# Expert weights of a mixture-of-experts layer: what one 2 MB transfer holds

**Profile.** How to read it: one execution, slowest core, us unless ns; L and a number is a source line. 1 busy time by engine, 2 the same in 40 slices (tenths; PEclk the granted TensorE clock), 3 DMA queues, 4 the chain that set the end, 5 groups by cost and what they waited for, 6 DMA issues and landing times.

```text
span 1256.5 us, 15710 instructions
## 1 busy us (share of the span) xinstructions
PE 1206.8 (96%) x6465; PEld 619.6 (49%) x6465; DVE 364.2 (29%) x743; ACT 179.0 (14%) x435; POOL 57.4 (5%) x138
## 2 busy tenths in 40 slices
PE   8999999999999999989999999998989898989997
PEld 7857888855434434343454343442434343434344
DVE  3165445534221322211212212130312222121334
ACT  3135304111101001010101110101101010101103
POOL 5211000100000000000000000000000000000001
PEclk9999999999999999997999999998999999999999
DMA  9937712598999999999999999999999999999971
GB/s 347 295 140 253 293 68 70 216 424 344 414 425 425 426 427 428 428 427 429 400 428 399 429 426 429 427 427 428 429 427 429 428 428 429 428 428 421 421 306 37
DMA packets 57131, 461.19 MB, mean 367 GB/s; under 512 B 5730, under 2 KB 7051, under 8 KB 27634
## 3 DMA queue, kind: packets, MB, share of 16 engines
q1 hardware_dynamic: 51584, 445.17, 85.2%
q0 software_dynamic: 3280, 10.75, 2.6%
q10 hardware_dynamic: 2210, 4.43, 1.1%
HBM read 454.41 MB, written 6.39 MB: 367 GB/s over the span
## 4 chain that ended last, share of the span: by engine, by line
PE 74%; DMA 24%; DVE 1%; issue 0%; ACT 0%; SPq 0%; ACTq 0%; POOLq 0%; POOL 0%
PE bank L1227 29%; DMA arena<-in_w_gate_dram 14%; PE bank L767 9%; PE bank L1265 8%; DMA arena<-in_w_up_dram 5%; PE bank L1317 5%; DMA arena<-in_w_down_dram 4%; PE bank L819 3%; PE bank L1115 2%; PE bank L748 2%; PE bank L1364 1%; PE bank L1243 1%; PE bank L808 1%; PE bank L961 1%; PE bank L985 1%; PE bank L1381 1%
## 5 line engine op out<-in xcount | busy, mean ns | idle before, releaser
L1227 PE MATMUL bank<-arena 128*64 128x512 f32 x2336 | 512.9, 595 | 6.1 <-DMA arena<-in_w_up_dram 3.0
L1227 PEld LDWEIGHTS bank<-arena 128*64 128x64 f32 x2336 | 167.7, 137 | 334.2 <-issue 332.2
L1265 PE MATMUL bank<-arena 128*64 128x512 f32 x720 | 167.1, 618 | 28.5 <-DMA arena<-in_w_gate_dram 28.5
L1265 PEld LDWEIGHTS bank<-arena 128*64 128x64 f32 x720 | 55.9, 142 | 127.2 <-issue 127.0
L767 PE MATMUL bank<-arena 128*128 128x264 f32 x512 | 116.6, 389 | 0.0
L2173 DVE TENSOR_TENSOR arena<-bank,arena 128x264 f32<-128x264 f32 x112 | 48.5, 433 | 204.5 <-PE bank L1317 203.5
L767 PEld LDWEIGHTS bank<-arena 128*128 128x128 f32 x512 | 97.2, 191 | 17.1 <-issue 0.2
L2155 DVE COPY arena<-bank 128x512 f32<-128x512 f32 x16 | 19.8, 1240 | 222.4 <-PE bank L1227 222.4
L2127 DVE TENSOR_SCALAR arena<-bank 128x512 f32<-128x512 f32 x32 | 20.7, 687 | 175.9 <-PE bank L1227 164.8
L1317 PE MATMUL bank<-arena 128*128 128x264 f32 x256 | 68.1, 411 | 0.4 <-ACT arena L1647 0.4
L1631 ACT ACTIVATE arena<-arena 128x1024 f32<-128x1024 f32 x16 | 16.9, 1056 | 349.1 <-DVE arena L2117 349.1
(11 more groups left out here) (268 smaller groups left out, 807.7 us busy)
## 6 DMA issues: line engine op xcount, KB each, us to landing
arena<-in_w_gate_dram SPq DMA_DIRECT2D x52, 2048.0 KB, 22.6
arena<-in_w_up_dram SPq DMA_DIRECT2D x52, 2048.0 KB, 23.6
arena<-in_w_down_dram SPq DMA_DIRECT2D x52, 2048.0 KB, 22.1
arena<-in_w_in_dram SPq DMA_DIRECT2D x13, 2048.0 KB, 13.1
arena<-in_w_gate_dram SPq DMA_DIRECT2D x24, 1024.0 KB, 22.3
arena<-in_w_up_dram SPq DMA_DIRECT2D x24, 1024.0 KB, 12.4
arena<-in_w_down_dram SPq DMA_DIRECT2D x22, 1024.0 KB, 14.4
out_dram<-arena POOLq DMA_DIRECT2D x9, 512.0 KB, 7.3
```

The lines of the kernel that those rows point to most:

```text
L1227: ins = pe.matmul(out[c][hp(one), :], src[:, k * P + CAP * one:k * P + CAP * one + CAP], w[one][:, j, halves(c)], start=(first and k == 0) ...
L1265: ins = pe.matmul(GATE[c][hp(one), :], xT_e[:, k * P + CAP * one:k * P + CAP * one + CAP], w[one][:, j, halves(c)], start=(k == 0), stop=F ...
```

**Starting point.**

| | before |
|---|---|
| median of 3 runs (lowest to highest) | 1255.45 us (1254.96 to 1261.91) |
| profiled execution: time, span | 1258.3 us, 1256.5 us |
| PE busy, share of the span | 1206.8 us, 96% |
| PE weight loads busy | 619.6 us, 49% |
| DVE, ACT, POOL busy | 364.2, 179.0, 57.4 us |
| DMA: moved, mean rate over the span | 461.19 MB, 367 GB/s |
| DMA packets, of them under 8 KB | 57131, 27634 |

**Reference program.**

```python
logits = xt @ w_router + b_router
top_v, top_i = lax.top_k(logits, 4)          # 4 of 32 experts for each token
top_w = jax.nn.softmax(top_v, axis=-1)
...
def expert_block(args):                      # w_gate, w_up, w_down: (32, 1024, 1024) float32
    xb, e = args
    gate = jnp.minimum(xb @ w_gate[e] + b_gate[e], 7.0)
    up = jnp.clip(xb @ w_up[e] + b_up[e], -7.0, 7.0)
    act = (up + 1.0) * gate * jax.nn.sigmoid(1.702 * gate)
    return act @ w_down[e] + b_down[e]
```

**Change tried.** From the third pair on, each 2 MB transfer holds the 256 rows that one step needs of both experts of the pair. In each partition that is two runs of 8 KB in HBM, one per expert, where it was one run of 16 KB of one expert. Places, sizes and the number of transfers stay. PE waits for one transfer at the start of each step, and counts the place as used at the end of each step.

```diff
             def load_twin(at_, e):
 
-                sp.dma_start(twin[at_ % (RING // 2)], parts_4[at_ // 4 % 3][e + 2 * (at_ // 12) + at_ % 2, at_ // 2 % 2])\
-                  .then_inc(s_twin[at_ % (RING // 2)], 16)
+                n, m, g = at_ // NGRAN, at_ // 4 % 3, at_ % 4
+                both = parts_4[m][bass.ds(e + 2 * n, 2), g // 2, :, 2 * (g % 2):2 * (g % 2) + 2]
+                sp.dma_start(twin[at_ % (RING // 2)].rearrange("p (o j) n -> p o j n", o=2),
+                             both.rearrange("o p j n -> p o j n")).then_inc(s_twin[at_ % (RING // 2)], 16)
...
                         if twins:
-                            at_ = NGRAN * n + 4 * m + g // 2 * 2 + one
-                            pe.wait_ge(s_twin[at_ % (RING // 2)], i0 * (16 * 2 * NGRAN // RING) - 48 + 16 * (at_ // (RING // 2) + 1))
-                            yield twin[at_ % (RING // 2)][:, 2 * (g % 2):2 * (g % 2) + 2]
+                            at_ = NGRAN * n + 4 * m + g
+                            if one == 0:
+                                pe.wait_ge(s_twin[at_ % (RING // 2)], i0 * (16 * 2 * NGRAN // RING) - 48 + 16 * (at_ // (RING // 2) + 1))
+                            yield twin[at_ % (RING // 2)][:, 2 * one:2 * one + 2]
...
-                                    if j == 1 and c == 1 and not (g == 3 and one == 1) and (g % 2 or not twins):
+                                    if j == 1 and c == 1 and not (g == 3 and one == 1) and (one or not twins):
                                         ins.then_inc(s_used, n_used)
...
-                                    if j == 1 and c == 1 and (g % 2 or not next_twins):
+                                    if j == 1 and c == 1 and (one or not next_twins):
                                         ins.then_inc(s_used, 2 if next_twins else 1)
```

**Forecast.** The prediction took the transfers to set the pace where the change acts. It summed 1255 + 13 (shorter runs) - 4 (pauses) = 1264 us, then put it at 1262 us for transfer size, range 1252 to 1269 us.

**Effect.** Change in run time: +0.81%.

| | before | after |
|---|---|---|
| median (lowest to highest), 7 runs each | 1257.06 us (1254.96 to 1261.91) | 1267.71 us (1265.06 to 1269.39) |
| ratio after / before | | 1.0081, 95% interval 1.0066 to 1.0095 |
| span of the profiled execution | 1256.5 us | 1267.6 us |
| DMA packets | 57131 | 77099 |

The kernel became slower by about 10 us. The bytes moved are the same, 461.19 MB. The packets are 19968 more, which is 156 transfers x 128 partitions: each run of 16 KB has become two packets. The count under 8 KB is the same before and after, 27634, so the new packets hold 8 KB.

A forecast was written before the change was run, and what follows sets the result against it.

The forecast's parts named there:

- The prediction's mechanism: Where the change acts, transfers set the pace; a PE wait taken away at one step comes back at a later one.
- The rate term: The changed transfers' 8 KB runs move 421 GB/s, not 428, so 327 MB take 777 us, 13 us more.
- The side it called strongest: Lower rate belongs wholly to 1 MB size; 2 MB transfers keep 428 GB/s, earlier free places close pauses: about 1251 us.
- The pauses: At 590 to 620 and 650 to 680 us, transfers ran at 400 and 396 GB/s; about 4 us together can be won.
- places that come free earlier: In the strongest opposing case, these close the pauses while 2 MB transfers keep 428 GB/s, giving about 1251 us.

**Why the prediction was right, and which term was mis-sized.**

**The main cause: twice as many packets for the same bytes, in a stage that the transfers bound.** The change makes two packets of 8 KB out of each 16 KB. With the DMA engines as busy as before (share 1.01) the rate of the expert weights fell from 428 to 421 or 422 GB/s. For the 327 MB of the changed transfers that is 327.2 / 0.4215 - 327.2 / 0.428 = 12 us. Three runs show that it is the packets. With the old order and old waits kept, whole 16 KB runs in HBM, and only the landing place split so that packets hold 8 KB, the kernel took 1269.3 us against 1257.8 for the kernel before. With the new order kept and each run put back to 16 KB (so that the middle pairs multiply by other rows than they need) it took 1255.8 us. With the old order and packets of 4 KB it took 1293.6 us against 1256.3.

Per packet, with 16 engines sharing the rate: 16384 B x 16 / 428 GB/s = 612 ns, 8192 B x 16 / 422 = 311 ns, 4096 B x 16 / 409 = 160 ns. Two packets of half the size take 9 to 10 ns longer than one in both steps. So an engine pays about 10 ns for each packet in these three sizes, an estimate from the rates. The records of single packets in the trace of the kernel before bear it out over a wider range: their median times are 46 ns at 1 KB, 84 at 2 KB, 160 at 4 KB, 311 at 8 KB and 614 at 16 KB, so two packets of half the size take 8 to 9 ns longer than one at every step. The Trainium skill's page "DMA: Bandwidth & Descriptors", section "Bandwidth", names about 10.5 ns a packet for the 64 packets of a 4 KB transfer issued from GpSimd. That is the time of a whole transfer divided by its packets and not the cost of a packet on one engine, so the likeness of the two numbers does not show that they are the same thing, and no run here tests it.

**The prediction's mechanism held.** It said that the stage is bound by the transfers, that a wait of PE taken away at one step would come back at a later one, and that shorter runs would cost rate, if they were what made the last pair's transfers slower. With the new order and runs of 16 KB, PE's waits at the gate matrices fell from 28.5 to 22.0 us, and those at the up and down matrices rose from 5.2 to 14.7. With the change as it stands all three together rose from 33.7 to 45.8 us, about what the slower transfers cost. The prediction named the length of the runs in HBM; the runs show that it is the number of packets, since a run left whole there lost as much when only its landing place was split.

**The rate term was right in its sum and then shaded away.** The prediction worked out 13 us from the rate of the last pair's 1 MB transfers (421 GB/s, also with 8 KB runs), and came to 1264 us. It then took 2 us off, since a part of that low rate might belong to the smaller size of those transfers. This step failed: the changed transfers hold 2 MB and run at 421 too, and packets of 8 KB in the old order do the same. Between 1 and 2 MB the size of the transfer has no measurable part in it. The side it called strongest, 2 MB transfers that keep 428 GB/s with a time of 1251 us, did not occur.

**The pauses were worth somewhat less than the 4 us allowed.** The prediction read about 4 us of lost transfer time from two stretches at 400 and 396 GB/s. They are gone after the change. The new order by itself, with runs of 16 KB, was worth 2.5 us (0.9 to 4.0), and there the two stretches ran at 427. A cost of about 12 us and a gain of about 2.5 come near the 10.2 us (8.3 to 11.9) that were measured. The predicted 1262 us stood 6.5 us above the 1255.45 us from which it was summed; over seven runs the kernel before took 1257.06 us, so 1.6 us of the miss lie in that base.

**What stays open.** What closed the pauses in the kernel after is not shown. The forecast put it down to places that come free earlier, but with the old order and packets of 8 KB the same stretches also ran at 421 and 418 GB/s, and that kernel (ratio 1.0097 to before, 1.0069 to 1.0125) can't be told from the kernel after (1.0081, 1.0066 to 1.0095). TensorE's clock may have a part in it as well. In the kernel before, the first pause (600 to 610 us, 340 GB/s) comes right behind 580 to 600 us, where PE worked without a gap at a granted clock of 0.61 and 0.54, most of the time at the lower of its two levels, 1.2 instead of 2.4 GHz; in the 20 us ahead of that it had been busy for 16.7 us. With the new order and 16 KB runs the clock there was 0.51 and 0.80, a shorter spell, without a pause; over whole executions that kernel's mean granted clock was 0.989 to 0.995, the other's 0.981 to 0.991. How much of the 2.5 us is the clock's is not shown. Whether the pauses come in every execution isn't known, since only one execution of the kernel before was profiled. The new order with packets of 4 KB was not measured. The runs also don't separate a cost on the reading side of a packet from one on the writing side: leaving 16 KB runs whole in HBM saved nothing measurable, but their packets were still cut to what the landing place could hold.

**What to carry to other kernels.**

Where the DMA engines are busy without a gap, a finer order of loading can win only the time in which they paused; count those stretches first, and set against them the packets that the finer order adds, at the per-packet cost which the trace itself gives from transfers with other run lengths. A packet's length is set by the contiguous run on both sides, so a change of the layout in SBUF alone can cost as much as one in HBM. To try an order without its price, load other data of the same size in the old shape and keep the new waits; the results are then of no use, only the time is.

**What the runs showed that was not expected.**

The cost of a packet is still visible in large packets: halving them from 16 KB costs 1.5% of the rate (428 to 421 or 422 GB/s), halving again 3% (to 409). The Trainium skill's page "DMA: Bandwidth & Descriptors", section "Rules for kernel authors", asks for at least 1 MiB a transfer for maximum bandwidth. Here all the changed transfers hold 2 MB and their rates still differ by 4.4%, from 428 to 409 GB/s, with the size of their packets, so the measurement adds a rule on the packet beside the one on the transfer.

In the runs with the new order the median time from issue to landing rose from 22.6 us to 27.2 us at an unchanged 428 GB/s, and to 29.9 us at 421. In the slowest kernel, with the old order and packets of 4 KB at 409 GB/s, it was 23.6 us. So that number did not follow the rate; it tells more of how early a transfer was issued than of how slowly it moved.
